# Router and expert tables multiplied as plain float32 from the DMA slots, marks made for four tokens at once, seven table slots

**Profiler page.** How to read it: one execution, slowest core, us unless ns; L and a number is a source line. 1 busy time by engine, 2 the same in 40 slices (tenths; PEclk the granted TensorE clock), 3 DMA queues, 4 the chain that set the end, 5 groups by cost and what they waited for, 6 DMA issues and landing times.

```text
span 865.3 us, 9470 instructions; the slowest of 8 cores (848.4 to 865.4 us)
## 1 busy us (share of the span) xinstructions
PE 724.5 (84%) x3316; PEld 590.2 (68%) x3316; DVE 752.3 (87%) x1190; ACT 484.4 (56%) x603; POOL 433.6 (50%) x176
## 2 busy tenths in 40 slices
PE   5996694999997899677877777677699999999995
PEld 5996674788885676455756565556588888677774
DVE  2879699554668899999699999999996999999996
ACT  2436554543945864545555556555565666666663
POOL 2364986510365796865555555455443334333331
PEclk9887686789998999887677778867788889999999
DMA  8988571200259888775745465455579999999891
GB/s 264 336 285 234 177 235 57 97 1 1 99 183 302 281 284 290 262 242 195 242 155 190 173 205 200 161 184 198 189 219 317 341 308 306 314 312 302 316 311 64
DMA packets 28639, 191.05 MB, mean 221 GB/s; under 512 B 3336, under 2 KB 3592, under 8 KB 6960
## 3 DMA queue, kind: packets, MB, share of 16 engines
q1 hardware_dynamic: 28592, 190.45, 66.2%
HBM read 189.92 MB, written 0.52 MB: 220 GB/s over the span
## 4 chain that ended last, share of the span: by engine, by line
DVE 68%; PE 14%; ACT 5%; issue 4%; DMA 4%; POOL 4%; SPq 1%; DVEq 0%; ACTq 0%
DVE rest_part L419 25%; DVE hot L1548 13%; DVE hot L1546 7%; DVE conv L1263 6%; DMA wkv<-wkv 2%; PE ps L539 2%; POOL xall_lo L1174 2%; PE ps L534 2%; PE ps L535 2%; DVE a_lo L1564 2%; DVE weighed L1558 2%; PE ps L566 2%; PE ps L568 2%; PE ps L567 2%; ACT hi_part L911 2%
## 5 line engine op out<-in xcount | busy, mean ns | idle before, releaser
L419 POOL TENSOR_TENSOR rest_part<-ring,hi_part 128x1024 fp32r<-128x1024 f32 x144 | 372.7, 2608 | 354.0 <-ACT hi_part L911 353.9
L911 ACT ACTIVATE hi_part<-ring 128x1024 fp32r<-128x1024 f32 x302 | 298.8, 1051 | 44.1 <-PE ps L539 23.4
L419 DVE TENSOR_TENSOR rest_part<-ring,hi_part 128x1024 fp32r<-128x1024 f32 x158 | 294.6, 1890 | 16.2 <-ACT hi_part L911 15.7
L1548 DVE TENSOR_SCALAR hot<-iota,selT 128x128 f16<-128x128 f16 x256 | 126.2, 532 | 0.0
L534 PE MATMUL ps<-hi_part,x_hi 128*128 128x512 f32 x268 | 125.7, 469 | 0.1
L535 PE MATMUL ps<-hi_part,x_lo 128*128 128x512 f32 x268 | 120.7, 450 | 0.0
L539 PE MATMUL ps<-rest_part,x_hi 128*128 128x512 f32 x268 | 98.2, 452 | 21.4 <-DVE rest_part L419 19.6
L534 PE MATMUL ps<-hi_part,a_hi 128*128 128x512 f32 x256 | 107.2, 419 | 0.0
L535 PE MATMUL ps<-hi_part,a_lo 128*128 128x512 f32 x256 | 104.2, 407 | 0.0
L539 PE MATMUL ps<-rest_part,a_hi 128*128 128x512 f32 x256 | 85.2, 416 | 12.0 <-DVE rest_part L419 12.0
L539 PEld LDWEIGHTS ps<-rest_part,x_hi 128*128 128x128 f32 x268 | 59.3, 226 | 40.5 <-DVE rest_part L419 24.1
(11 more groups left out here) (250 smaller groups left out, 1116.3 us busy)
## 6 DMA issues: line engine op xcount, KB each, us to landing
ring<-utab SPq DMA_DIRECT2D x64, 1024.0 KB, 5.7
ring<-vtab SPq DMA_DIRECT2D x64, 1024.0 KB, 6.9
ring<-wfront SPq DMA_DIRECT2D x35, 1024.0 KB, 9.1
xall<-xall SPq DMA_DIRECT2D x8, 512.0 KB, 20.2
xtok<-xtok SPq DMA_DIRECT2D x8, 512.0 KB, 8.3
wkv<-wkv SPq DMA_DIRECT2D x1, 1280.0 KB, 21.5
ring<-wfront SPq DMA_DIRECT2D x2, 512.0 KB, 8.6
wq<-wq SPq DMA_DIRECT2D x1, 1024.0 KB, 17.5
```

What stands on the lines that cost most here:

```text
L419: eng.tensor_tensor(rest_part[place], ring[place], hi_place(q), ALU.subtract).then_inc(S["lo_" + lo_engine(q)], 1)
L911: fn(hi_place(q), ring[:, s % RING, q % 2], ACT.Copy).then_inc(S["hi_ready"], 1)
L1548: ins = dv.tensor_scalar(hot1[:, i % 2, part, t, :], iota16[:], selT[:, 0, tok:tok + 1], selT[:, 2 + part, tok:tok + 1], ALU.is_equal, ALU ...
```

**Timings so far.**

| what | value |
|---|---|
| three runs | 874.16, 873.44, 870.95 us (median 873.44) |
| profiled execution, span of the slowest core (core 7) | 865.3 us |
| spans of the 8 cores | 848.4 to 865.4 us |
| instructions | 9470 |
| HBM read | 189.92 MB |
| busy: TensorE matmul / VectorE / ScalarE / GpSimd | 84% / 87% / 56% / 50% |

**Reference program.**

```python
h = x + merged @ w_out                 # conv branch and latent attention, gated and merged
xn = rms_norm(h, norm_ffn_g)
q  = (xn @ w_q).reshape(tokens, 8 heads, 2, 128)         # router, 1024 x 2048
sc = einsum("thcd,hckd->thck", q, sub_keys)              # scores against 2 x 128 keys a head
s1, i1 = top_k(sc[:, :, 0], 16); s2, i2 = top_k(sc[:, :, 1], 16)
top_s, pos = top_k(s1[..., :, None] + s2[..., None, :], 16)
idx = 128 * i1[...] + i2[...]                            # of 128 x 128 = 16384 experts
g   = softmax(top_s)
act = gelu(einsum("thkd,td->thk", u_tab[idx], xn)) * g
y   = h + einsum("thk,thkd->td", act, v_tab[idx])
out = rms_norm(y, norm_final_g)
```

**Patch.** The router and both tables are multiplied as plain float32 straight from their slots, with `whole_chunks` for the router and u and with two matmuls a tile for v. `is_split` is true for the slots 8 to 27 alone. So the rounded copies, the rests, `x_hi`, `x_lo`, `a_hi` and `a_lo` of these stages are gone, and GpSimd has nothing left to do after slot 27. The places of the rounded copies go to the ring: from slot 36 on it has seven places (`WIDE_RING`). The marks of a job are made by four VectorE instructions of 128 x 512 (`one_hots`), the first of which has a semaphore that the last two wait for. The turning of `sel` moves from panel 11 to panel 14, and two gate jobs follow each panel from 15 to 30. The load of the last gain moves from the start of stage (c) to just before slot 24.

```diff
-SEL_PANEL = 11
+WIDE_RING = RING + 2
+SEL_PANEL = 14
 def is_split(q):
-    first_panels = 2 * S_U <= q < 2 * S_U + 4 * HALF_SPLIT
-    return q >= 2 * S_GATE and not (first_panels and (q // 2 - S_U) % 2 == 0)
+    return 2 * S_GATE <= q < 2 * S_ROUTER
@@ slot_places
+    for s in range(SLOTS):
+        place = s % RING if s < S_U else (s - S_U + S_U % RING) % WIDE_RING
+        turns.append(1 + sum(k == place for k in places))
+        earlier.append(users.get(place))
+        places.append(place)
+        users[place] = s
@@ SyncE
-            if s >= RING:
-                sp.wait_ge(S["used"], 2 * (s - RING + 1))
+            if SLOT_EARLIER[s] is not None:
+                sp.wait_ge(S["used"], 2 * (SLOT_EARLIER[s] + 1))
+            elif s >= S_U:
+                sp.wait_ge(S["used"], 2 * S_ROUTER)
-        for s in range(S_OUT, S_V + RING):
-            slot(s)
-        wait_job(sp, "g", G_JOBS - 1)
         load(gain_out[:], d["gain_out"].to_broadcast([P, D]), S["gain_in"])
-        for s in range(S_V + RING, SLOTS):
+        for s in range(S_OUT, SLOTS):
             slot(s)
@@ TensorE
-                    pe.wait_ge(S["x_lo_ready"], half + 1)
-                split_chunks(S_ROUTER + 2 * n + half, x_hi, x_lo, 4 * half, n % 2)
+                    wait_read(pe, "xT", half)
+                whole_chunks(S_ROUTER + 2 * n + half, xnT, 4 * half, n % 2)
-            if p < HALF_SPLIT:
-                whole_chunks(S_U + 2 * p, xnT, 0, p % 2)
-            else:
-                split_chunks(S_U + 2 * p, x_hi, x_lo, 0, p % 2)
-            split_chunks(S_U + 2 * p + 1, x_hi, x_lo, 4, p % 2)
+            for half in range(2):
+                whole_chunks(S_U + 2 * p + half, xnT, 4 * half, p % 2)
-            pe.wait_ge(S["a_ready"], i + 1)
+            wait_read(pe, "hiddenT", i)
             for n in range(4):
                 a = 4 * i + n
-                split_piece(2 * S_V + a, lambda k: (a_hi[:, i % 2, n, :], a_lo[:, i % 3, n, :], ps[:, 6 + k, :], a == 0,
-                                                    a == TILES - 1))
+                rows = slot_ready(S_V + a // 2)[:, a % 2 * D:(a % 2 + 1) * D]
+                for k in range(2):
+                    last = mm(ps[:, 6 + k, :], weighed[:, i % 3, n, :], rows[:, k * HALF:(k + 1) * HALF], start=a == 0,
+                              stop=a == TILES - 1)
+                last.then_inc(S["used"], 1)
@@ ScalarE
-            round_panel(S_ROUTER + 2 * n + 2)
-            round_pieces(first, first + 2)
-            round_pieces(first + 2, first + 4)
-        for i in range(1, PANELS):
-            weighed_rounded(i)
-            round_panel(S_V + 2 * i)
@@ VectorE
-            for t in range(G_TOK):
-                tok = G_TOK * i + t
-                dv.tensor_scalar(hot2[:, i % 2, t, :], iota16[:], selT[:, 1, tok:tok + 1], None, ALU.is_equal)
-                for part in range(2):
-                    ins = dv.tensor_scalar(hot1[:, i % 2, part, t, :], iota16[:], selT[:, 0, tok:tok + 1],
-                                           selT[:, 2 + part, tok:tok + 1], ALU.is_equal, ALU.mult)
+            group = [P, G_TOK, P]
+            numbers = iota16[:].unsqueeze(1).to_broadcast(group)
+            chosen = [selT[:, k, G_TOK * i:G_TOK * (i + 1)].unsqueeze(2).to_broadcast(group) for k in range(4)]
+            dv.tensor_tensor(same1[:, i % 2], numbers, chosen[0], ALU.is_equal).then_inc(S["same_ready"], 1)
+            dv.tensor_tensor(hot2[:, i % 2], numbers, chosen[1], ALU.is_equal)
+            v.wait_ge(S["same_ready"], i + 1)
+            for part in range(2):
+                ins = dv.tensor_tensor(hot1[:, i % 2, part], same1[:, i % 2], chosen[2 + part], ALU.mult)
-                rests(2 * S_U + 4 * p + 4 + 2 * n, 2)
+        for i in range(G_JOBS):
+            one_hots(i)
+        wait_read(v, "g", G_JOBS - 1)
+        for i in range(PANELS):
+            weigh(i)
```

More of the change, by code:

```diff
@@ L191, in lo_engine @@
 def lo_engine(q):
[L193 to L197, removed]
+    return "pool" if q < 2 * S_CONVOUT or q % 2 == 1 else "dve"
 def panel_g_jobs(p):
@@ L293, in build @@
     gmat = at("gmat", [P, TILES, P], 64)
-    ring = at("ring", [P, RING, 2, SPLIT], 128)
+    ring = at("ring", [P, WIDE_RING, 2, SPLIT], 128)
     rest_part = at("rest_part", [P, RING, 2, SPLIT], 128, f32r)
@@ L437, in slot @@
         def slot(s):
[L439 to L440 removed]
+            if SLOT_EARLIER[s] is not None:
+                sp.wait_ge(S["used"], 2 * (SLOT_EARLIER[s] + 1))
+            elif s >= S_U:
+                sp.wait_ge(S["used"], 2 * S_ROUTER)
             src = d["wfront"][s] if s < S_U else d["utab"][s - S_U] if s < S_V else d["vtab"][s - S_V]
[L442 removed]
+            load(ring[:, SLOT_PLACE[s]].rearrange("p a b -> p (a b)"), src, S["slot_in"][SLOT_PLACE[s]])
         half = KC // 2
@@ L516, in slot_ready @@
         def slot_ready(s):
-            pe.wait_ge(S["slot_in"][s % RING], (s // RING + 1) * 16)
-            return ring[:, s % RING].rearrange("p a b -> p (a b)")
+            pe.wait_ge(S["slot_in"][SLOT_PLACE[s]], SLOT_TURN[s] * 16)
+            return ring[:, SLOT_PLACE[s]].rearrange("p a b -> p (a b)")
         def done(ins):
@@ L1104, in _ @@
                 key_scores(n - 2)
-        def weighed_rounded(i):
-            wait_read(sc, "hiddenT", i)
-            if i >= 2:
-                sc.wait_ge(S["used"], 2 * S_V + 4 * (i - 1))
-            fn(a_hi[:, i % 2], weighed[:, i % 3], ACT.Copy).then_inc(S["a_hi_ready"], 1)
-        for p in range(PANELS):
-            first = 2 * (S_U + 2 * p + 2)
-            round_pieces(first, first + 2)
-            if p == PANELS - 1:
-                weighed_rounded(0)
-            round_pieces(first + 2, first + 4)
+        for p in range(PANELS):
             wait_job(sc, "hidden", p)
@@ L1440, in _ @@
         v.wait_ge(S["x_in"], 16)
-        rests(2 * S_ROUTER, 1)
         residual(0)
-        rests(2 * S_ROUTER + 1, 2)
         residual(1)
-        rests(2 * S_ROUTER + 3, 1)
-        for g in range(2):
-            part = [flat(x[:, 4 * g:4 * g + 4, :]) for x in (x_lo, xnT, x_hi)]
-            v.wait_ge(S["x_hi_ready"], g + 1)
-            dv.tensor_tensor(*part, ALU.subtract).then_inc(S["x_lo_ready"], 1)
-        rests(2 * S_ROUTER + 4)
         v.wait_ge(S["hsq_ready"], 1)
@@ L1454, in _ @@
         inverse(col(C_HSS), col(C_HSS), D, "hvar_ready")
-        for n in range(2, 4):
-            rests(2 * S_ROUTER + 4 * n)
         def best_of_heads(h):
@@ L1559, in weigh @@
                      "hiddenT", i)
-        def weighed_rest(i):
-            v.wait_ge(S["a_hi_ready"], i + 1)
-            dv.tensor_tensor(a_lo[:, i % 3], weighed[:, i % 3], a_hi[:, i % 2], ALU.subtract).then_inc(S["a_ready"], 1)
         for h in range(HEADS + 1):
             best_of_heads(h)
-        for p in range(HALF_SPLIT - 1, PANELS):
-            if p == PANELS - 1:
-                wait_read(v, "g", G_JOBS - 1)
-                weigh(0)
-                weigh(1)
-            for n in range(2):
-                rests(2 * S_U + 4 * p + 4 + 2 * n, 2)
-                if p == PANELS - 1 and n == 0:
-                    weighed_rest(0)
-                retrieval_step = 2 * (p - HALF_SPLIT) + n
-                if retrieval_step == 0:
-                    positions()
-                elif 1 <= retrieval_step <= 6:
-                    key_numbers((retrieval_step - 1) // 3, (retrieval_step - 1) % 3)
-                elif p == SEL_PANEL - 2 and n == 0:
-                    weights()
-            if p >= SEL_PANEL:
-                if p == SEL_PANEL:
-                    wait_read(v, "selT")
-                for i in panel_g_jobs(p + 1):
-                    one_hot(i)
-        for i in range(PANELS - 1):
-            weighed_rest(i + 1)
-            rests(2 * S_V + 4 * i + 4, 2)
-            if i + 2 < PANELS:
-                weigh(i + 2)
-            rests(2 * S_V + 4 * i + 6, 2)
+        positions()
+        for n in range(2):
+            for part in range(3):
+                key_numbers(n, part)
+        weights()
+        wait_read(v, "selT")
+        for i in range(G_JOBS):
[3 more added lines that the diff above has]
+            weigh(i)
         wait_job(v, "values")
```

45 lines of the change are left out of this document (20 added, 25 removed).

**Predicted.** VectorE was taken to bound both tables before, TensorE after. Stages 287.75 + 30.9 + 237.2 + 233.4 + 7.9 = 797.1 us of span, 68.3 below 865.4; 873.44 - 68.3 = 805 us, range 795 to 868.

**Outcome.** The kernel now needs 6.5% less time.

The changed kernel took 821.74 us in the median of its five runs (813.56 to 876.3), the kernel before 872.93 (870.17 to 874.16, five runs). The ratio of the times is 0.9346, with a 95% interval from 0.9295 to 0.9398, about 57 us faster; it is taken over runs in which no die is held behind the other by a low clock, of these five 813.56 and 813.61. In the median run cores 0 and 1 had mean granted clocks of 0.932 and 0.926 and spans of 819.7 and 819.9 us, the other six 795.9 to 799.9. In the run of 876.3 four cores had about 0.86 and spans of 851 to 875 us. Measured once more (last experiment), the same changed kernel took 804.67 us, a ratio of 0.9261 [0.9231, 0.9292].

A forecast was written before the change was run, and what follows sets the result against it.

The forecast's parts named there:

- Start of the router: End of the front part: stays at 287.75 us, bounds -1 to +2 us, taken as 0.
- Router: Router stage: 8 plain slots, three turnings and two key scores make 30.9 us, against 28.84 before.
- Table u: Stage of table u: 64 plain slots, gate jobs and small items make 237.2 us, against 325.27 before.
- Table v: Stage of table v: plain slots and 30 turnings make 233.4 us, against 215.68, so 17.7 slower.
- From span to time: Whole kernel: the median of the runs lies 8.1 us above the profiled span.
- Marks: Gate jobs in table u: 3.4 us a job on VectorE, hidden behind TensorE up to 3.44 us a job.
- Selection: Table u: selection weights ready before TensorE wants them after panel 14, near 425 us, hidden by about 15 us.
- Loads: Router and both tables: mean need of 285 GB/s, just hidden behind TensorE at 287 GB/s.
- The rival, 263 GB/s as all there is: Router and tables: loads become the bound at 263 GB/s, 40 us more, time 845; chance 0.07.
- VectorE as the bound of before: Both tables before the change: VectorE bound, busy 314.68 of 325.27 us in u and 206.50 of 215.68 in v.
- The clock, rival one: After the start: TensorE's clock falls to 0.81 for most of the rest, time 923 us; chance 0.17.
- The rival of a low clock for part of the way: After the start: low clock for 100 to 330 us on the slowest core, time 824 to 868; chance 0.17.

The follow-up runs named there:

- the half-split kernel: Kernel before with router and first slot of each table u panel plain, second split, rests on VectorE from panel 6 and throughout table v: 758.77 us, ratio 0.8656.

**Why the prediction was right, and where it was off.**

The direction, the bound after the change and every stage of the sum from the router on were right within 2.1 us; the start ahead of them, one price and the share of VectorE's own work in the cause were off. The median of 821.74 us lies inside the range of 795 to 868, but above the 797 to 815 given to the forecast itself: the two medians differ by 51 us and the ratio makes it 57, where 68.3 was forecast. In the median run six cores have spans of 795.9 to 799.9, about the sum of 797.1, and the two with a lower clock have 20 us more; so the distance to the forecast of 805 comes from those two cores. Set against the profiled span of the slowest core, the sum missed 14.6, of which 11.6 in one term.

- **Start of the router: the term that failed.** Taken at 287.75 with -1 to +2 us; it was 299.37 on core 7, +11.6. The bounds looked only at what the edit puts ahead of the router, and not at the front part's own clock. From 185 to 260 us six cores had 0.81, while cores 2 and 3 had 1.00 and started at 290.7 and 289.8. Stretches of low clock in the front part stood in the earlier trace rows and were weighed only for the new stages. That the edit doesn't cause the loss is shown by the same kernel repeated, where all eight cores have 1.00 from 185 to 260 us and none starts later than 292.6. Even there the start is later than 287.75, and the slowest of eight cores sets the time. That is an early execution against a usual one and no cost of the edit: the kernel with the wide marks alone, whose front part is that of before, starts its router at 287.5 to 291.7 us on its eight cores, the one with plain v alone at 288.3 to 293.1, and the changed kernel, repeated, at 288.3 to 292.6.
- **Router:** 30.9 forecast, 32.94 on core 7, at 0.93 in the mean, as the low clock lasted until about 312 us. On core 2 it was 30.6 (290.69 to 321.25).
- **Table u:** 237.2 forecast, 238.42 measured; on core 2 router and u together took 269.0 for 268.1. The count of plain slots at 3.44 us, small items and gate jobs holds.
- **Table v:** 233.4 forecast, 233.07 measured, and the loss against before, 17.7 forecast, is 17.4. **Final norm:** 7.86 and 7.90.
- **From span to time.** The prediction added 8.1 us, the distance of the median from one profiled span. The changed kernel's profiled run lies only 1.9 us above the span of its slowest core (813.56 and 811.7). The rest of the 8.1 was the spread between executions of the kernel before. That the 805 is met by the repeated measurement, 804.67, is therefore in part luck: 797.1 + 1.9 would have been 799, and the slowest core's later start (its span was 802.5) and the too large addition nearly cancel.
- **Marks:** 3.4 us a job was too high; 2.41 was measured, near the lower bound of 2.3. Multiplying by the spread-out operand costs 0.68 us for 512 elements like the comparison, not 1.12. The 1.12 was a price read off a stretched instruction. The multiplication of 4.49 us at 373.66 ran beside a subtraction of GpSimd from 373.02 on; in the changed kernel, where GpSimd is silent, the same instruction takes 2.29, as long as the comparison. First the kernel before (GpSimd in order of time; the group of the multiplication, busy us and mean ns), then the changed one:

```profile
373.02 2.98 POOL L419 TENSOR_TENSOR rest_part<-ring,hi_part 128x1024 fp32r<-128x1024 f32 x1 [8.98 <-ACT hi_part L911]
377.91 5.79 POOL L419 TENSOR_TENSOR rest_part<-ring,hi_part 128x1024 fp32r<-128x1024 f32 x2 [1.91 <-ACT hi_part L911]
...
L1522 DVE TENSOR_TENSOR pick<-pick,best_keyf 128x2048 f32<-128x2048 f32 x2 | 8.9, 4470 | 0.0
```

```profile
L1495 DVE TENSOR_TENSOR pick<-pick,best_keyf 128x2048 f32<-128x2048 f32 x2 | 4.6, 2292 | 0.1
```

The hold-up that the prediction named for the marks was thus in one of its own prices too; the wrong price did no harm, as both 2.4 and 3.4 stay under the 3.44 at which the cover ends. The forecast that the wide marks buy nothing by themselves held, in both directions (old marks in the changed kernel; wide marks in the kernel before).

- **Selection:** the weights were done at 421.6 us, the turning came at 437.54: 16 us of cover, where 15 were forecast. Counted from the router's start, the exponential ran after 119.8 us (419.14 - 299.37), where the prediction had 116.
- **Loads:** 263 to 290 GB/s were asked for and given with a DMA share of 0.79 to 0.86, and five slots do as well as seven. The rival, 263 GB/s as all there is, was wrong: the half-split kernel draws 300 and 319 in its two stages.
- **VectorE as the bound of before** was right as a reading and incomplete as a cause. The prediction named the mutual hold-up and then treated removal of VectorE's work as needed. Silencing GpSimd alone gives 0.9164, and 61 of the 87 us in table u. The pair of marks of 4.74 us is longer by 4.2 than one of 0.53, nearly two subtractions of 2.40 and not one.
- **The clock, rival one** (0.81 for most of the rest) did not happen in the profiles: 482 and 493 us without a gap at 1.00. The page "TensorE: Matmul & The Clock Gate" of the Trainium skill, part 1, has a limiter hold a die at 13/16 while dense matmuls last on three of its cores or more. The level agrees (0.81 in the front part on six cores), "while the load lasts" does not: with all eight cores on dense matmuls it went away at about 312 us and stayed away. The rival of a low clock for part of the way did show in single runs: each of the first five has two cores or more with a mean clock below 0.935, and 821.74 lies just under the 824 from which that rival was counted (876.3 here, 892.64 and 905.8 among the experiments lie above its 868). What starts such a stretch stays open.

**What to carry to other kernels.**

When two engines work side by side on SBUF, read the longest instances of a short instruction, not only its mean: if they fall on another engine's instructions, the cheap cure is to take work away from that other engine, even by giving it to the one that looks full. Read the price of an instruction where that other engine is idle, or a stretched one becomes a wrong term. Weigh a change that spares the bound engine stage by stage; here it was worth 87 us in one table and cost 22 in the other, and the half of it is better than the whole. And take the forecast of a start from all cores, since a stretch of low clock ahead of the change can cost more than the edit's own terms.

**What the hardware did that was not expected.**

- GpSimd's subtraction of 128 x 1024 delays a VectorE instruction by nearly its own length, whether that is short or long: 0.68 to 2.83 us for a mark, 1.23 to as much as 3.43 for a subtraction, 2.29 to 4.49 for a multiplication of 2048 elements.
- Not every VectorE instruction is delayed. The reduction in the kernel before, which reads one tensor, takes its usual 2.27 us beside the second of the two GpSimd subtractions that last from 377.91 to 383.70:

```profile
381.38 2.27 DVE L1524 TENSOR_REDUCE sel<-pick 128x128 f32<-128x2048 f32 x1
```

The marks of before, which read one tensor and a column of numbers, are delayed; what tells the two apart is not shown here.

- VectorE needs the same time for a comparison and a multiplication with a spread-out operand: 0.68 us for 512 elements and 2.29 for 2048, when GpSimd is silent.
- TensorE at the clock of 0.81 comes in stretches that can leave out a pair of cores of a die: from 185 to 260 us cores 0 and 1 of the changed kernel had it and cores 2 and 3 had 1.00.
- Eight cores at once drew 326 to 337 GB/s each over 180 us of table v in the half-split kernel, at a DMA share of 0.98 to 1.00. There the loads are at their limit, with TensorE busy 177 to 180 us of it as well. Its cores 0 and 4 from 550 to 730 us, columns as in the stage tables:

```profile
550.00:730.00 180.00, 178.88 (x803) 136.45 (x801) 165.23 (x170) 128.12 (x142) 0.00 (x0) 1.00 1.00 336
...
550.00:730.00 180.00, 179.66 (x801) 142.06 (x800) 165.36 (x170) 128.08 (x143) 0.00 (x0) 0.96 0.98 326
```
